# One more of eight blocks scaled by ScalarE in each seam's token tiles, and one half unit of attention a round later

**Profiler page.** One profiled execution on the slowest core, in us unless ns is written; L12 is line 12 of the kernel. 1 busy time (PEld: TensorE's weight loads), 2 busy tenths in 40 slices (PEclk: granted clock), 3 DMA queues, 4 the chain that ended last, 5 costly groups with the idle time before them and its releaser, 6 DMA issues.

```text
span 924.6 us, 12495 instructions
## 1 busy us (share of the span) xinstructions
PE 886.5 (96%) x4399; PEld 699.8 (76%) x4399; DVE 715.3 (77%) x1060; ACT 469.7 (51%) x784; POOL 137.5 (15%) x202
## 2 busy tenths in 40 slices
PE   3999999999999999999989999999999999999997
PEld 1688766777888888778767888888877887878875
DVE  1598689688767767889788778678699898977575
ACT  2462358565444444473295434444455776545762
POOL 0011130315000120022211220120001210001000
PEclk9899999999999999999999999999999999999999
DMA  9996844278998898757736898898866456795101
GB/s 347 382 389 240 284 174 153 83 278 302 403 353 273 306 333 275 249 188 238 246 133 238 301 341 302 273 335 296 291 230 241 147 182 205 246 370 186 40 24 46
DMA packets 121325, 229.37 MB, mean 248 GB/s; under 512 B 8699, under 2 KB 64734, under 8 KB 121274
## 3 DMA queue, kind: packets, MB, share of 16 engines
q1 hardware_dynamic: 94800, 141.57, 43.5%
q0 software_dynamic: 24304, 86.49, 26.6%
q10 hardware_dynamic: 2170, 0.64, 0.3%
HBM read 227.60 MB, written 1.08 MB: 247 GB/s over the span
## 4 chain that ended last, share of the span: by engine, by line
PE 70%; DVE 17%; issue 4%; ACT 4%; DMA 3%; SPq 0%; POOL 0%; ACTq 0%; DVEq 0%; POOLq 0%
PE bank L2249 20%; PE bank L2251 20%; PE bank L2250 20%; DVE w_lo L1359 3%; DVE job_sum L1376 1%; DMA x<-x_dram 1%; DVE w_lo L1494 1%; DMA w_land<-ev_w_in_dram 1%; PE bank L2915 1%; DVE mx L1661 1%; PE bank L2690 1%; PE bank L2322 1%; ACT w_hi L738 1%; DVE x L1438 1%; ACT xfull L1147 1%
## 5 line engine op out<-in xcount | busy, mean ns | idle before, releaser
L2249 PE MATMUL bank<-w_hi,xT_hi 128*128 128x512 f32 x784 | 314.7, 401 | 5.2 <-DVE xT_lo L1507 2.2
L2251 PE MATMUL bank<-w_hi,xT_lo 128*128 128x512 f32 x784 | 306.3, 391 | 0.0
L2250 PE MATMUL bank<-w_lo,xT_hi 128*128 128x512 f32 x784 | 305.8, 390 | 0.0
L1359 DVE TENSOR_TENSOR w_lo<-w_land,w_hi 128x2048 fp32r<-128x2048 f32 x107 | 245.4, 2296 | 76.7 <-ACT w_hi L738 76.5
L738 ACT ACTIVATE w_hi<-w_land 128x2048 fp32r<-128x2048 f32 x107 | 204.5, 1915 | 105.9 <-PE bank L2251 97.7
L2249 PEld LDWEIGHTS bank<-w_hi,xT_hi 128*128 128x128 f32 x784 | 147.5, 188 | 42.7 <-issue 7.2
L2251 PEld LDWEIGHTS bank<-w_hi,xT_lo 128*128 128x128 f32 x784 | 147.3, 188 | 31.9
L2250 PEld LDWEIGHTS bank<-w_lo,xT_hi 128*128 128x128 f32 x784 | 147.8, 188 | 27.9
L1376 DVE SCALAR_TENSOR_TENSOR job_sum<-a_land,silu_c,job_sum 128x1024 f32<-128x1024 f32 x112 | 144.5, 1290 | 6.5 <-DMA a_land<-ada_w_dram 2.0
L2249 PE MATMUL bank<-w_hi,hT_hi 128*128 128x512 f32 x164 | 64.9, 396 | 0.1
L2251 PE MATMUL bank<-w_hi,hT_lo 128*128 128x512 f32 x164 | 64.0, 390 | 0.0
(11 more groups left out here) (370 smaller groups left out, 1151.7 us busy)
## 6 DMA issues: line engine op xcount, KB each, us to landing
w_land<-ffn_w_dram SPq DMA_DIRECT2D x132, 512.0 KB, 5.6
a_land<-ada_w_dram POOLq DMA_DIRECT2D x40, 1024.0 KB, 5.8
a_land<-mod_w_dram POOLq DMA_DIRECT2D x24, 1024.0 KB, 6.1
w_land<-od_pw_w_dram SPq DMA_DIRECT2D x24, 512.0 KB, 4.8
w_land<-ev_w_in_dram SPq DMA_DIRECT2D x20, 512.0 KB, 10.5
w_land<-ada_w_dram SPq DMA_DIRECT2D x16, 512.0 KB, 9.8
a_land<-kv_mod_w_dram POOLq DMA_DIRECT2D x8, 1024.0 KB, 6.7
w_land<-rg_w_in_dram SPq DMA_DIRECT2D x16, 512.0 KB, 6.0
```

Of the source, the lines that this page charges most:

```text
L1359: dve.tensor_tensor(w_lo[PLACE[u]][:, :], w_land[n % N_LAND][:, :], w_hi[PLACE[u]][:, :].bitcast(F32), ALU.subtract).then_inc(s_lo, 1)
L2249: pe.matmul(dst, hi, whi, start=start, stop=False)
L2250: pe.matmul(dst, hi, wlo, start=False, stop=False)
L2251: return pe.matmul(dst, lo, whi, start=False, stop=stop)
```

**Old kernel.**

| what | value |
|---|---|
| time, median of 3 runs | 926.57 us (926.43 to 927.1) |
| profiled execution | 926.29 us, span 924.6 us |
| TensorE / VectorE / ScalarE busy | 886.5 us (96%) / 715.3 us (77%) / 469.7 us (51%) |
| granted TensorE clock, mean | 0.995 of full speed |
| a block scaled by VectorE / by ScalarE, median | 405 ns / 450 ns |
| a block's copy on ScalarE / remainder on VectorE, median | 308 ns / 292 ns |
| TensorE idle ahead of block 3 of tile 0, second to fifth seam | 0.20, 0.22, 0.82, 0.17 us |
| VectorE idle ahead of the residual in the first seam | 0.29 us, ended by TensorE |

**Task.**

```python
y = x32 * lax.rsqrt(jnp.mean(x32 * x32, axis=-1, keepdims=True) + EPS)
h = y * g * (1 + scale) + shift          # rmsnorm, then modulate
x = x + gate * mixer(h)                  # then the next norm
...
p = softmax(concat([s_sel, s_own]))      # causal attention: one block of 256 keys
out = (p @ v * silu(g)) @ w_out
```

**Modification.** In the tiled seams VectorE scales blocks 0, 1 and 2 and ScalarE the other five, in the order 4, 3, 5, 6, 7, one after each of its first five copies. ScalarE's block 3 lies in the bank that VectorE reads, and is scaled after VectorE's block 2 is done. In second attention the second half of the fourth weight unit is subtracted in round 14 and no longer in round 13.

```diff
-TILED = {..., "tr": NT * KT, "full": NT * 4, "act_full": NT * 4, "hi": NT * KT,
+TILED = {..., "tr": NT * KT, "full": NT * 3, "act_full": NT * 5, "hi": NT * KT,
...
                 def upper(t, k):
                     cols = slice(t * P, t * P + P)
-                    act.wait_ge(*seen("tr", stage, KT * t + 8))
-                    act.activation(full[:, k, cols], bank[banks[t][1]][:, P * (k - 4):P * (k - 4) + P], ACT.Identity,
+                    if k == 3:
+                        act.wait_ge(*seen("full", stage, 3 * t + 3))
+                    else:
+                        act.wait_ge(*seen("tr", stage, KT * t + 8))
+                    act.activation(full[:, k, cols], bank[banks[t][k // 4]][:, P * (k % 4):P * (k % 4) + P], ACT.Identity,
                                    scale=a_col[:, k:k + 1], bias=mc(shift, k, 1)).then_inc(sem("act_full"), 1)

+                uppers = (4, 3, 5, 6, 7)
                 for t in range(NT):
...
                     for k in range(KT):
                         if (t, k) == (0, 6) and residual_steps is not None:
                             half_squares(stage, residual_steps, (3,))
-                        act.wait_ge(*(seen("full", stage, 4 * t + k + 1) if k < 4 else seen("act_full", stage, 4 * t + k - 3)))
+                        if k < 3:
+                            act.wait_ge(*seen("full", stage, 3 * t + k + 1))
+                        else:
+                            act.wait_ge(*seen("act_full", stage, 5 * t + uppers.index(k) + 1))
                         act.activation(hi[:, k, cols], full[:, k, cols], ACT.Copy).then_inc(sem("hi"), 1)
-                        if k < 4:
-                            upper(t, k + 4)
+                        if k < 5:
+                            upper(t, uppers[k])
...
-                    if k < 4:
+                    if k < 3:
                         if k == 0:
                             dve.wait_ge(*seen("tr", stage, n + 4))
                         dve.tensor_scalar(full[:, k, t * P:t * P + P], ...
...
-                if n in (1, 2, 3, 4, 7, 8, 10, 13):
+                if n in (1, 2, 3, 4, 7, 8, 10, 14):
                     first = n in (1, 3, 7, 10)
-                    u = BASE["att_in"] + {1: 6, 2: 6, 3: 7, 4: 7, 7: 8, 8: 8, 10: 9, 13: 9}[n]
+                    u = BASE["att_in"] + {1: 6, 2: 6, 3: 7, 4: 7, 7: 8, 8: 8, 10: 9, 14: 9}[n]
```

More of the change, by code:

```diff
@@ L153 @@
 SPLIT = {"full": KT, "hi": KT, "lo": KT}
-TILED = {"ss": 2 * NT, "ms": NT, "rstd": NT, "xn": NT, "tr": NT * KT, "full": NT * 4, "act_full": NT * 4, "hi": NT * KT,
+TILED = {"ss": 2 * NT, "ms": NT, "rstd": NT, "xn": NT, "tr": NT * KT, "full": NT * 3, "act_full": NT * 5, "hi": NT * KT,
          "lo": NT * KT}
```

**After the run.** Change in run time: +0.13%.

In 22 paired runs the changed kernel took 928.09 us (median; 927.02 to 929.19), the kernel before 926.96 us (925.56 to 927.78): a ratio of 1.0013, 95% interval 1.0007 to 1.0019. It is 1.13 us slower. The profiled execution took 928.82 us with a span of 927.2 us.

A forecast was written before the change was run, and what follows sets the result against it. The prediction took TensorE, busy 96% of the span, as the bound, so that only its stops count. It summed 926.57 + 0.84 (seams) - 0.8 (attention) = 926.6 us, between 925.6 and 927.5.

The forecast's parts named there:

- The slip itself: In a seam's tile, ScalarE's scaling of block 3 must wait for VectorE's block 2 and, with what follows, slips by 0.21 us.
- its freed block: VectorE loses one scaled block per tile but stands idle there, because its remainder of block 2 needs ScalarE's later copy.
- Tile 0: In a seam's first tile, TensorE's wait for block 3's remainder grows by 0.21 us in four of five seams: 0.84 us slower.
- In the first seam: VectorE itself waits 0.29 us for TensorE ahead of the residual there, which covers the slip.
- tile 1 has other work ahead of it and costs nothing: In the second tile of each seam, the slip was claimed to add no time.
- Attention: In second attention, the later half unit frees the last maximum; of TensorE's 1.07 us wait, 0.8 us gained up to the end.

**Why the prediction was wrong.**

The prediction was 926.6 us with a range up to 927.5; the change took 928.09 us, 1.13 us more than the kernel before, which itself took 926.96 us in the paired runs, 0.39 us more than in the three runs the prediction started from.

**The main cause of the measured outcome** is that ScalarE, which takes block 3 over, may scale it only when VectorE is done with block 2 of the same PSUM bank (the memory in which TensorE leaves its results), and in the order 4, 3, 5, 6, 7 it comes to block 3 too early. All behind it slips by a quarter of a microsecond, in both tiles of a seam. The seams alone cost 2.38 us (929.75 against 927.37 us). With the same load on both engines but the order 4, 5, 3, 6, 7 they cost 0.40 us (927.77). The attention half of the change gains 1.14 us alone (926.23). Together that is 1.24 us slower, against 1.13 us measured for the whole.

**The slip itself was right.** The prediction took 0.21 us from the end of VectorE's block 2. ScalarE's scaling starts 0.03 us behind that end, and the residual part stands 2.33 us behind the tile's first scaling where it stood 2.09: 0.24 us.

**VectorE gains nothing from its freed block.** As predicted, it idles 0.50 us ahead of the remainder of block 2 where it used to scale. Its busy time fell by 2.8 us, and no end came earlier by that.

**Tile 0 was right, in size a little low.** Predicted: TensorE's stop ahead of block 3 of a seam's first tile grows in four of five seams, 0.84 us in all. In the third seam it grew from 0.22 to 0.46 us; four seams passed on 0.25, 0.25, 0.24 and 0.25 us, 0.99 us in all. In the first seam the residual waited for TensorE already, and it did not move against the tile's first scaling (2.46 us before, 2.45 after), as predicted.

**The step that failed is "tile 1 has other work ahead of it and costs nothing".** It held for blocks 0 to 4 of a seam's second tile (tile 1) and not for block 5. VectorE's program puts the second half of a weight unit, 1.22 us, between the remainders of blocks 4 and 5. By that the remainder of block 5 came, in the kernel before, just as TensorE reached block 5: in the third seam it started at 505.00 and takes 0.29 us, and TensorE's matmul came at 505.42, 0.23 us behind the one ahead, with no stop. There was no reserve, so the slip went straight through: the matmuls of blocks 4 and 5 took 1.63 us in place of 1.40, and 1.28 us more in the five seams together. With the change in the second tile of each seam alone the kernel took 928.53 us, 1.16 us more than before. That term is what the sum lacked. The rows of TensorE's matmuls in the view of the waits do not show it, before or after. The rows of its weight loads did, before the change already: in three of the five seams the load for block 5 waited 0.16 to 0.19 us for VectorE's remainder, which says that the remainder was the last thing to come. After the change it waits 0.41 to 0.43 us in all five. With tile 0's 0.99 us and tile 1's 1.28 us, less the 1.06 us of attention, the trace gives 1.21 us where the prediction's sum had 0.04 (0.84 less 0.8).

**Attention was right in its mechanism and low in size.** Predicted was 0.8 us, with part of TensorE's 1.07 us given back by the half unit in its new place. About all of it came: from the maximum of round 14 to the last operation the trace takes 1.06 us less, and with the half unit moved alone the kernel was 1.14 us faster. The half unit now runs from 896.73 on, beside the exponential and TensorE's transpose and product behind it, and takes next to nothing back: from that transpose to VectorE's last operation it takes 26.29 us, 26.26 before.

**Why the wait is there.** The kernel keeps two engines from reading one PSUM bank at once. The Trainium skill, page "PSUM — Partial Sum Buffer", section "PSUM bank collisions raise a hardware error", says that two different engines on the same bank and quadrant (32 partitions) at once raise an error, two reads included. In the trace ScalarE's block 3 starts 0.03 to 0.04 us behind the end of VectorE's block 2 in all ten tiles, as the kernel orders; no run here shows what an overlap does.

**What stays open.** The stretches behind the first and the second seam's tile 1 grew by 0.57 and 0.36 us, more than the 0.28 us that blocks 4 and 5 took longer in each of the two. With attention alone changed, the same two stretches moved by -0.18 and +0.22 us (189.80 against 189.98, 92.83 against 92.61), so most of the rest may be scatter between executions. That tile 0 costs the remaining 1.22 us of the seams is a difference of two runs; no run changed tile 0 alone. The interval of the order 4, 5, 3, 6, 7 (0.9999 to 1.0017) leaves open whether it is slower than before at all; its trace shows 0.68 us more at blocks 4 and 5 of the second tiles.

**What to carry to other kernels.**

Work moved from a busy engine to a less busy one can bring a new wait with it, as here where both then read one bank, and the place in the receiving engine's order decides its price: one place later, 1.98 of 2.38 us were gone. Before a slip is called free, compare the end of what is delivered with the start of what uses it, block by block, and read the waits of the weight loads beside those of the matmuls: the hand-over without reserve stood in no matmul's row, but in the load's. And in an engine's order, the short step that another engine waits for goes ahead of the long one that nobody needs yet: moving the 1.22 us half unit behind the last maximum was worth 1.1 us.

**What the runs showed of the hardware.**

Where a copy on ScalarE reads what the scaling right ahead of it on the same engine has written, and the kernel has it wait for that scaling's semaphore, it started 0.48 to 0.49 us behind the scaling's start in all ten tiles of the order 4, 5, 3, 6, 7 (503.20 to 503.69, for one). A copy that reads something older started 0.34 to 0.35 us behind the scaling ahead of it in the other 40 cases (502.66 to 503.00, for one). So some 0.14 us of the overlap of successive instructions are lost where one waits for the one right ahead; what the pair would do without the semaphore, no run shows.
